# Each weight block's low-half products moved behind all its high-half products

## The chip, the cores and the metric

One Trainium2 chip, one of its cores. The metric is the device time of one execution in microseconds, as the median over runs; the kernel before took 1526.46 us (3 runs, 1524.61 to 1528.94). The kernel is written directly in the instructions of the five engines, with semaphores between them.

## What is computed

Two transformer-like blocks of two layers each run on one sequence of 256 tokens and 1024 features in fp32, batch 1. Cut to what matters:

```python
def first_block(x, ...):                      # layers 0 and 1
    for layer in range(2):
        xn = rmsnorm(h, norm1[layer])
        u, q, k, v, g_pool, g_attn = split(xn @ w_in[layer])
        merged = sigmoid(g_pool) * (pool(u) @ w_a[layer]) + sigmoid(g_attn) * (attention(q, k, v) @ w_b[layer])
        h = h + merged @ w_o[layer]
        a, gval = split(rmsnorm(h, norm2[layer]) @ w_up[layer])
        h = h + (gelu(conv3(a)) * gval) @ w_down[layer]
    return rmsnorm(h, norm_f)

def second_block(x, ...):                     # layers 2 and 3
    # layer 2: mixer of a gated linear recurrence (hgrn2) and a state-space layer (s5)
    # layer 3: latent attention (mla); both followed by the same conv feed-forward with silu
    ...
```

The weights come to some 261 MB in fp32 and each is used once, against 256 tokens. Every product `x @ w` is asked for at nearly fp32 accuracy.

## The kernel before

**Split products.** TensorE multiplies in fp32r, which keeps fewer bits than fp32. Each operand is therefore split into a high part (the value rounded to fp32r) and a low part (the rest), and a product is the sum of three: `w_hi * x_hi`, `w_hi * x_lo` and `w_lo * x_hi`. The three accumulate in the same place of PSUM.

**Blocks.** All weights are cut into 248 blocks of up to 128 x 2048 fp32 (1 MB), the list `PLAN`. A block covers 256 or 512 output columns and `kc` chunks of 128 input features, mostly 256 columns and 8 chunks. For each block i four engines work in turn, all in the order of `PLAN`:
- SyncE's queue loads the block from HBM to `raw[i % 4]` once `mm_done` tells that block i - 4 is finished.
- ScalarE rounds it to `w_hi[i % 3]` (line 1045) and gives `w_hi_ready`; it waits for the landing and for `mm_done` of block i - 3.
- VectorE subtracts, `w_lo = raw - w_hi`, in the place of `raw` (line 1406), and gives `w_lo_ready`.
- TensorE runs the block's matmuls and gives `mm_done` with the last.

**Two loops on TensorE.** `gemm(i, hi, lo, chunks_at, dst, middle)` runs a block with matmuls of 256 columns (kind "f": weights stationary, tokens moving) or of up to 512 (kind "t": tokens stationary, weights moving); its matmul is line 559. `gemm_halves(i, both, chunks_at)` serves the feed-forward stages (22 "up" blocks and 12 "down" blocks a layer): there the high and the low part of the activations lie side by side, so one wide matmul of 512 columns makes both products with `w_hi`, and one of 256 columns, a half, makes the product with `w_lo`; its matmul is line 588. Both loops begin with a wait for `w_lo_ready` of the block. For each output tile of 128 columns they go through the chunks, and for each chunk through its two or three products. Block 0 has a wait of its own, since it comes in two halves.

**Activations in pairs.** Between two stages h is normalised and split chunk by chunk: when the last block of a stage has given two chunks of its result, VectorE adds them to h (lines 1463 to 1473), ScalarE makes the high part (line 1070, or 1058), and VectorE the low part (line 1429 in `feed`, line 1415 in `lo`), which gives `x_ready`. A stage's first block waits for `x_ready` four times, for chunks 0, 2, 4 and 6 (`BY_PAIR`), each at the first matmul that uses the chunk. Since the last pair comes late, both loops then run in two parts:

```python
parts = [range(b.kc)]
if 6 in todo:
    parts = [range(0, 6), range(6, 8)]
for part in parts:
    for off, _, pairs, c0, n, _ in b.tiles:
        for k in part:
```

The first part takes chunks 0 to 5 of every tile, the second chunks 6 and 7 of every tile.

**What sets the order.** Nothing is scheduled by a program; each engine has its instructions in the order written here, and TensorE takes its matmuls in order. `middle` marks the two blocks in the output projection of layer 2 that signal in their middle.

Of the kernel before, what the change touches and what calls it, by code (L numbers as in the profile page):

```python
# [14 lines left out]
P = 128  # L15
S = 256
# [24 lines left out]
BANK = 512  # L41
# [167 lines left out]
def two_blocks_kernel(nc, a):  # L209
    ctx = ExitStack()  # L210
    with ctx:
# [58 lines left out]
        low = tile("low", r_att + 8 * K, [P, 2, 2, S])  # L270
# [107 lines left out]
        w_hi_ready, w_lo_ready = sem("w_hi_ready"), sem("w_lo_ready")  # L378
        mm_done = sem("mm_done")
# [133 lines left out]
        def _(pe):  # L513
            me = Side(pe, None)

            def gemm(i, hi, lo, chunks_at=(), dst=G, middle=False):
# [4 lines left out]
                wl = w_lo[i % RAW][:, 0:b.used].rearrange("p (c n) -> p c n", c=b.kc)  # L521
                if i:
                    pe.wait_ge(w_lo_ready, i + 1)
                else:
                    pe.wait_ge(w0_lo_half, 1)
                if b.freed:
                    pe.wait_ge(read_out, b.freed)
                todo = dict(chunks_at)
                mm = None

                parts = [range(len(b.tiles[0][2]))]
# [33 lines left out]
            def gemm_halves(i, both, chunks_at=()):  # L565
# [3 lines left out]
                wl = w_lo[i % RAW][:, 0:b.used].rearrange("p (c n) -> p c n", c=b.kc)  # L569
                pe.wait_ge(w_lo_ready, i + 1)  # L570
                if b.freed:
                    pe.wait_ge(read_out, b.freed)
                todo = dict(chunks_at)
                dst, mm = out_banks(b), None
                parts = [range(b.kc)]
                if 6 in todo:
                    parts = [range(0, 6), range(6, 8)]
                for part in parts:
                    for off, _, pairs, c0, n, _ in b.tiles:
                        for k in part:  # L580
                            wc, xc = pairs[k]
                            if xc in todo:
                                me.take(*todo.pop(xc))
                            wide = (dst[:, off:off + BANK], wh[:, wc, c0:c0 + P], both[:, xc, :, :])
                            half = (dst[:, off:off + S], wl[:, wc, c0:c0 + P], both[:, xc, 0, :])
                            fresh, end = b.start and k == 0, b.stop and k == len(pairs) - 1
                            for m, (out, lhs, rhs) in enumerate((half, wide) if end else (wide, half)):
                                mm = pe.matmul(out, lhs, rhs, start=fresh and m == 0, stop=end and m == 1,  # L588
                                               skip_group_check=True)
                me.give(mm, mm_done)  # L590
# [1842 lines left out]
```

## Time and profile before

| | |
|---|---|
| median of 3 runs | 1526.46 us (1524.61 to 1528.94) |
| the profiled execution | 1528.17 us, of which the span from first to last instruction is 1526.4 us |
| instructions | 24848, of them 10676 matmuls |
| TensorE busy | 1495.3 us, 98% of the span |
| VectorE busy | 1109.8 us, 73% |
| ScalarE busy | 770.3 us, 50% |
| GpSimd busy | 472.0 us, 31% |
| read from HBM | 261.30 MB, 176 GB/s over the span |
| mean granted clock of TensorE | 0.993 of 2.4 GHz |

Busy time is the union of the spans of an engine's instructions. Matmuls are pipelined: one of 256 columns is shown with 0.28 us and the next starts 0.12 us later, so a pace is read from the starts, or from a long stretch divided by its count. An idle gap of TensorE is counted from the end of that modelled span. PE is TensorE, DVE VectorE, ACT ScalarE, POOL GpSimd; L588 is line 588.

### The profile page before, as it was taken

The numbers are of one execution on the slowest core, as the hardware profiler recorded it, in microseconds if no ns is written. First come the engines' busy times: TensorE is split into PE (matmuls) and PEld (weight loads), VectorE is DVE, ScalarE is ACT, GpSimd is POOL, SyncE is SP. The second block draws the span as 40 slices with busy tenths as digits, with TensorE's granted clock in tenths as the row PEclk, the third lists the DMA queues.
The fourth block names the chain that finished last, engine by engine and source line by source line (L and its number), as shares of the span: only waits on it lengthen the run. The fifth ranks groups of instructions, "written<-read, shape, count | busy, mean of one in ns | idle before, by whom it ended". The sixth has DMA issues, their size and how long they took to land.

```text
span 1526.4 us, 24848 instructions
## 1 busy us (share of the span) xinstructions
PE 1495.3 (98%) x10676; PEld 1362.0 (89%) x10676; DVE 1109.8 (73%) x1170; ACT 770.3 (50%) x871; POOL 472.0 (31%) x288
## 2 busy tenths in 40 slices
PE   7999999999999999999999999999999999899997
PEld 6899999988887999999888889988888888888886
DVE  6656666788778647666888566968987578688863
ACT  6333453656543334544665447356655444566542
POOL 1203400145597607000254723002443000134510
PEclk9999999999999999999999999999999999999999
DMA  6575345555556564366455453335555533355552
GB/s 243 190 219 194 122 163 189 179 182 191 179 184 257 188 228 164 132 235 248 170 190 194 152 179 139 140 111 171 188 194 179 182 126 126 114 190 189 179 191 76
DMA packets 48345, 269.72 MB, mean 177 GB/s; under 512 B 11467, under 2 KB 14795, under 8 KB 19180
## 3 DMA queue, kind: packets, MB, share of 16 engines
q1 hardware_dynamic: 48236, 268.13, 49.8%
q8 instruction: 84, 1.38, 0.4%
q14 instruction: 25, 0.20, 0.0%
HBM read 261.30 MB, written 6.82 MB: 176 GB/s over the span
## 4 chain that ended last, share of the span: by engine, by line
PE 92%; DVE 4%; ACT 2%; issue 1%; DMA 1%; SPq 0%; DVEq 0%; ACTq 0%
PE gemm L559 35%; PE gemm L588 33%; PE aux L588 16%; DVE w_lo L1406 1%; ACT w_hi L1045 1%; PE aux L610 1%; PE gemm L984 1%; PE aux L559 1%; PE gemm L669 1%; DMA raw<-in_weights 1%; PE aux L786 0%; PE gemm L671 0%; PE aux L646 0%; PE aux L659 0%; PE aux L682 0%
## 5 line engine op out<-in xcount | busy, mean ns | idle before, releaser
L1406 DVE TENSOR_TENSOR w_lo<-raw,w_hi 128x2048 fp32r<-128x2048 f32 (+3 forms) x247 | 577.5, 2341 | 197.6 <-ACT w_hi L1045 194.8
L1045 ACT ACTIVATE w_hi<-raw 128x2048 fp32r<-128x2048 f32 (+3 forms) x247 | 458.7, 1858 | 331.8 <-PE gemm L559 214.9
L559 PE MATMUL gemm<-x_two,w_hi 128*128 128x256 f32 x1952 | 355.1, 284 | 0.0
L559 PEld LDWEIGHTS gemm<-x_two,w_hi 128*128 128x128 f32 x1952 | 304.3, 192 | 0.7
L559 PE MATMUL gemm<-x_two,w_lo 128*128 128x256 f32 x976 | 276.1, 283 | 0.0
L588 PE MATMUL gemm<-x_two,w_hi 128*128 128x512 f32 x672 | 234.6, 399 | 0.0
L2098 POOL TENSOR_TENSOR tmp<-tmp 128x512 f32<-128x512 f32 x24 | 36.4, 1518 | 498.8 <-ACT tmp L1072 480.2
L559 PEld LDWEIGHTS gemm<-x_two,w_lo 128*128 128x128 f32 x976 | 187.0, 192 | 0.0
L588 PE MATMUL gemm<-y_two,w_hi 128*128 128x512 f32 x528 | 185.5, 397 | 0.0
L588 PE MATMUL gemm<-x_two,w_lo 128*128 128x256 f32 x672 | 174.9, 281 | 0.0
L2218 POOL TENSOR_TENSOR cv<-cv,rstd 128x512 f32<-128x512 f32 x44 | 116.6, 2649 | 178.2 <-ACT cv L1124 178.2
L588 PE MATMUL gemm<-y_two,w_lo 128*128 128x256 f32 x528 | 144.2, 281 | 0.0
L2221 POOL TENSOR_TENSOR y_two<-cv,y_two 128x512 fp32r<-128x512 f32 x44 | 109.3, 2484 | 108.1 <-ACT y_two L1104 108.1
L588 PEld LDWEIGHTS gemm<-x_two,w_hi 128*128 128x128 f32 x672 | 122.1, 188 | 23.1
L588 PE MATMUL aux<-x_two,w_hi 128*128 128x512 f32 x384 | 135.8, 398 | 0.0
L588 PEld LDWEIGHTS gemm<-x_two,w_lo 128*128 128x128 f32 x672 | 126.9, 189 | 7.8
L588 PEld LDWEIGHTS gemm<-y_two,w_hi 128*128 128x128 f32 x528 | 98.1, 188 | 21.2
L1501 DVE SCALAR_TENSOR_TENSOR cv<-ar,par,cv 128x255 f32<-128x255 f32 (+1 forms) x176 | 110.2, 666 | 6.2 <-ACT cv L1118 4.7
L588 PEld LDWEIGHTS gemm<-y_two,w_lo 128*128 128x128 f32 x528 | 99.7, 189 | 2.1
L588 PE MATMUL aux<-x_two,w_lo 128*128 128x256 f32 x384 | 100.0, 281 | 0.0
L559 PE MATMUL gemm<-w_hi,x_two 128*128 128x512 f32 (+1 forms) x256 | 77.0, 381 | 7.7 <-DVE x_two L1429 4.2
L1100 ACT ACTIVATE low<-gemm 128x512 f32<-128x512 f32 x56 | 33.4, 597 | 97.5 <-PE gemm L588 97.5
(373 smaller groups left out, 2737.6 us busy)
## 6 DMA issues: line engine op xcount, KB each, us to landing
raw<-in_weights SPq DMA_DIRECT2D x223, 1024.0 KB, 4.8
raw<-in_weights SPq DMA_DIRECT2D x16, 768.0 KB, 4.3
raw<-in_weights SPq DMA_DIRECT2D x6, 512.0 KB, 3.7
raw<-in_weights SPq DMA_DIRECT2D x4, 576.0 KB, 3.6
s_inputs<-s_made SPq DMA_DIRECT2D x1, 2048.0 KB, 10.5
s_outputs<-s_cw SPq DMA_DIRECT2D x1, 2048.0 KB, 12.4
s_v<-s_inputs SPq DMA_DIRECT2D x1, 2048.0 KB, 9.3
s_cw<-s_outputs SPq DMA_DIRECT2D x1, 2048.0 KB, 10.8
```

What stands on the lines that cost most here:

```text
L559: mm = pe.matmul(out, lhs, rhs, start=fresh and m == 0, stop=end and m == 2, skip_group_check=True)
L588: mm = pe.matmul(out, lhs, rhs, start=fresh and m == 0, stop=end and m == 1, skip_group_check=True)
L610: mm = pe.matmul(A[:, o:o + S], ones[:, :], by_class(src[:, c, :]) if classes else src[:, c, :], start=c == 0, stop=c == count - 1, skip_g ...
L669: pe.matmul(G[:, o:o + P], va[:, t, n], pt[:, t, :], start=t == 0, stop=False, skip_group_check=True)
L984: mm = pe.matmul(G[:, o:o + S], lhs, rhs, start=c == 0 and t == 0 and m == 0, stop=c == DC - 1 and m == 2, skip_group_check=True)
L1045: me.give(act.activation(w_hi[i % SPL][:, 0:n], raw[i % RAW][:, 0:n], ACT.Copy), w_hi_ready)
L1100: me.give(act.activation(low[:, k % 2, :, :], halves_of(psum(i + k))[1], ACT.Copy), low_ready)
L1406: me.give(v.tensor_tensor(w_lo[i % RAW][:, 0:n], raw[i % RAW][:, 0:n], w_hi[i % SPL][:, 0:n].bitcast(F32), ALU.subtract), w_lo_ready)
L1501: ins = v.scalar_tensor_tensor(out=c[:, t, o0:o1], in0=x[:, t, o0 + sh:o1 + sh], scalar=vec(f"conv{k}.{n}", 2 * j + t), in1=c[:, t, o0:o1] ...
L2098: me.give(g.tensor_tensor(out, x, y, op), s)
L2218: me.give(g.tensor_tensor(c, c, scale, ALU.mult), act_scaled)
L2221: me.give(g.tensor_tensor(yl[:, 2 * j:2 * j + 2, :], c, yh[:, 2 * j:2 * j + 2, :].bitcast(F32), ALU.subtract), y_ready)
```

## The change

In `gemm` (except blocks 0 and 1 and the two `middle` blocks) and in `gemm_halves` the block begins with a wait for `w_hi_ready`. It then goes through all tiles and chunks with the products that use `w_hi`, waits for `w_lo_ready`, and goes through all tiles and chunks again with the product that uses `w_lo`. The waits for pairs of activations stand at the first matmul that uses the chunk, as before; the division into two parts is gone in the changed branches. In `gemm_halves` the last wide matmul of a tile stays behind the tile's halves where the block ends an accumulation. `mo_chunk` keeps its order.

```diff
--- before.py
+++ after.py
@@ -519,7 +519,10 @@
                 b = PLAN[i]
                 wh = w_hi[i % SPL][:, 0:b.used].rearrange("p (c n) -> p c n", c=b.kc)
                 wl = w_lo[i % RAW][:, 0:b.used].rearrange("p (c n) -> p c n", c=b.kc)
-                if i:
+                lows_last = i > 1 and not middle
+                if lows_last:
+                    pe.wait_ge(w_hi_ready, i + 1)
+                elif i:
                     pe.wait_ge(w_lo_ready, i + 1)
                 else:
                     pe.wait_ge(w0_lo_half, 1)
@@ -527,6 +530,28 @@
                     pe.wait_ge(read_out, b.freed)
                 todo = dict(chunks_at)
                 mm = None
+                if lows_last:
+                    for low in (False, True):
+                        if low:
+                            pe.wait_ge(w_lo_ready, i + 1)
+                        for off, kind, pairs, c0, n, t in b.tiles:
+                            o = (b.bank * BANK if b.banks else 0) + off
+                            out, tok = dst[:, o:o + (S if kind == "f" else n)], slice(t * P, (t + 1) * P)
+                            for k, (wc, xc) in enumerate(pairs):
+                                if xc in todo:
+                                    me.take(*todo.pop(xc))
+                                fresh = b.start and k == 0 and off % BANK == 0 and not low
+                                end = b.stop and k == len(pairs) - 1 and low
+                                if kind == "f":
+                                    high = [(wh[:, wc, c0:c0 + P], hi[:, xc, :]), (wh[:, wc, c0:c0 + P], lo[:, xc, :])]
+                                    rest = [(wl[:, wc, c0:c0 + P], hi[:, xc, :])]
+                                else:
+                                    high = [(hi[:, xc, tok], wh[:, wc, c0:c0 + n]), (lo[:, xc, tok], wh[:, wc, c0:c0 + n])]
+                                    rest = [(hi[:, xc, tok], wl[:, wc, c0:c0 + n])]
+                                for m, (lhs, rhs) in enumerate(rest if low else high):
+                                    mm = pe.matmul(out, lhs, rhs, start=fresh and m == 0, stop=end, skip_group_check=True)
+                    me.give(mm, mm_done)
+                    return
 
                 parts = [range(len(b.tiles[0][2]))]
                 if 6 in todo and b.kc == DC:
@@ -567,26 +592,28 @@
                 b = PLAN[i]
                 wh = w_hi[i % SPL][:, 0:b.used].rearrange("p (c n) -> p c n", c=b.kc)
                 wl = w_lo[i % RAW][:, 0:b.used].rearrange("p (c n) -> p c n", c=b.kc)
-                pe.wait_ge(w_lo_ready, i + 1)
+                pe.wait_ge(w_hi_ready, i + 1)
                 if b.freed:
                     pe.wait_ge(read_out, b.freed)
                 todo = dict(chunks_at)
                 dst, mm = out_banks(b), None
-                parts = [range(b.kc)]
-                if 6 in todo:
-                    parts = [range(0, 6), range(6, 8)]
-                for part in parts:
+                for low in (False, True):
+                    if low:
+                        pe.wait_ge(w_lo_ready, i + 1)
                     for off, _, pairs, c0, n, _ in b.tiles:
-                        for k in part:
-                            wc, xc = pairs[k]
+                        for k, (wc, xc) in enumerate(pairs):
                             if xc in todo:
                                 me.take(*todo.pop(xc))
                             wide = (dst[:, off:off + BANK], wh[:, wc, c0:c0 + P], both[:, xc, :, :])
                             half = (dst[:, off:off + S], wl[:, wc, c0:c0 + P], both[:, xc, 0, :])
                             fresh, end = b.start and k == 0, b.stop and k == len(pairs) - 1
-                            for m, (out, lhs, rhs) in enumerate((half, wide) if end else (wide, half)):
-                                mm = pe.matmul(out, lhs, rhs, start=fresh and m == 0, stop=end and m == 1,
-                                               skip_group_check=True)
+                            if not low:
+                                if not end:
+                                    mm = pe.matmul(*wide, start=fresh, stop=False, skip_group_check=True)
+                                continue
+                            mm = pe.matmul(*half, start=False, stop=False, skip_group_check=True)
+                            if end:
+                                mm = pe.matmul(*wide, start=False, stop=True, skip_group_check=True)
                 me.give(mm, mm_done)
 
             def mean_square(chunks, outs):
```

On TensorE, at the first block of the mixer's output projection of layer 0 (`ph` and `pl` are the high and low part of its activations; a number behind `w_hi` or `w_lo` is the buffer), the order before begins like this:

```order
L559 MATMUL gemm<-ph,w_hi_54 128x256 [waits x_ready,read_out,w_lo_ready]
L559 MATMUL gemm<-pl,w_hi_54 128x256
L559 MATMUL gemm<-ph,w_lo_57 128x256
L559 MATMUL gemm<-ph,w_hi_54 128x256
L559 MATMUL gemm<-pl,w_hi_54 128x256
L559 MATMUL gemm<-ph,w_lo_57 128x256
L559 MATMUL gemm<-ph,w_hi_54 128x256 [waits x_ready]
```

Three matmuls serve a chunk, the next wait for a pair comes after six, and the fourth such wait (chunk 6) comes after 36. The same place now:

```order
L552 MATMUL gemm<-ph,w_hi_54 128x256 [waits x_ready,read_out,w_hi_ready]
L552 MATMUL gemm<-pl,w_hi_54 128x256
L552 MATMUL gemm<-ph,w_hi_54 128x256
L552 MATMUL gemm<-pl,w_hi_54 128x256
L552 MATMUL gemm<-ph,w_hi_54 128x256 [waits x_ready]
L552 MATMUL gemm<-pl,w_hi_54 128x256
L552 MATMUL gemm<-ph,w_hi_54 128x256
L552 MATMUL gemm<-pl,w_hi_54 128x256
L552 MATMUL gemm<-ph,w_hi_54 128x256 [waits x_ready]
L552 MATMUL gemm<-pl,w_hi_54 128x256
L552 MATMUL gemm<-ph,w_hi_54 128x256
L552 MATMUL gemm<-pl,w_hi_54 128x256
```

Two matmuls serve a chunk, and the row behind these twelve carries the fourth wait. The low products follow behind both tiles.

On TensorE, at the first up block of the feed-forward stage of layer 0 (`x_two` holds both parts of the activations; `aux` is the PSUM tile it writes), the end of the first part before, from the last matmuls of chunk 5 in the second tile:

```order
L588 MATMUL aux<-x_two,w_hi_55 128x512
L588 MATMUL aux<-x_two,w_lo_57 128x256
L588 MATMUL aux<-x_two,w_hi_55 128x512 [waits x_ready]
L588 MATMUL aux<-x_two,w_lo_57 128x256 x2
L588 MATMUL aux<-x_two,w_hi_55 128x512 x2
L588 MATMUL aux<-x_two,w_lo_57 128x256 x2
L588 MATMUL aux<-x_two,w_hi_55 128x512
```

The wait for the last pair stands in front of the last eight matmuls of 32. The whole block now:

```order
L612 MATMUL aux<-x_two,w_hi_55 128x512 [waits x_ready,w_hi_ready]
L612 MATMUL aux<-x_two,w_hi_55 128x512
L612 MATMUL aux<-x_two,w_hi_55 128x512 [waits x_ready]
L612 MATMUL aux<-x_two,w_hi_55 128x512
L612 MATMUL aux<-x_two,w_hi_55 128x512 [waits x_ready]
L612 MATMUL aux<-x_two,w_hi_55 128x512
L612 MATMUL aux<-x_two,w_hi_55 128x512 [waits x_ready]
L612 MATMUL aux<-x_two,w_hi_55 128x512 x7
L614 MATMUL aux<-x_two,w_lo_57 128x256 [waits w_lo_ready]
L614 MATMUL aux<-x_two,w_lo_57 128x256 x7
L616 MATMUL aux<-x_two,w_hi_55 128x512
L614 MATMUL aux<-x_two,w_lo_57 128x256 x8
```

The same wait stands behind six matmuls, and one more wide matmul (line 616) ends the block. The other engines and the queues keep their order.

## Rows read from the trace of the kernel before

**Rows 1.** The page: TensorE's busy time, and its granted clock in 40 slices

```profile
PE 1495.3 (98%) x10676; PEld 1362.0 (89%) x10676; DVE 1109.8 (73%) x1170; ACT 770.3 (50%) x871; POOL 472.0 (31%) x288
PEclk9999999999999999999999999999999999999999
```

**Rows 2.** Waits of TensorE: us in total, times, longest

```profile
PE gemm L559 <- DVE x_two L1429: 4.2, 2, 4.0
...
PE gemm L559 <- DVE w_lo L1657: 2.5, 1, 2.5
```

**Rows 3.** Timeline near 1043 us: start, us, instruction; subtraction, then the block's first matmul

```profile
1039.88 3.38 DVE L1406 TENSOR_TENSOR w_lo<-raw,w_hi 128x2048 fp32r<-128x2048 f32 x1
...
1043.47 0.58 PE L588 MATMUL gemm<-x_two,w_hi 128*128 128x512 f32 x1
```

**Rows 4.** Chain that ended last: start, us, what, count of instructions

```profile
59.71 75.06 PE gemm L559 x624
...
336.22 11.28 PE gemm L588 x64
...
465.56 10.90 PE gemm L559 x48
...
1162.26 30.84 PE gemm L588 x176
...
1208.40 15.30 PE gemm L588 x88
...
1257.59 5.46 PE gemm L559 x24
```

**Rows 5.** Timeline, TensorE: first matmul of six stages, and one released by activations

```profile
255.76 0.28 PE L559 MATMUL gemm<-ph,w_hi 128*128 128x256 f32 x1
...
278.80 0.40 PE L588 MATMUL aux<-x_two,w_hi 128*128 128x512 f32 x1
...
915.58 0.40 PE L559 MATMUL gemm<-x_two,w_hi 128*128 128x256 f32 x2
...
1037.15 0.40 PE L588 MATMUL aux<-x_two,w_hi 128*128 128x512 f32 x1
...
1223.54 0.40 PE L559 MATMUL gemm<-x_two,w_hi 128*128 128x256 f32 x2
...
1326.41 0.40 PE L588 MATMUL aux<-xb_two,w_hi 128*128 128x512 f32 x1
...
1332.28 0.50 PE L588 MATMUL aux<-xb_two,w_hi 128*128 128x512 f32 x1 [1.47 <-DVE xb_two L1429]
```

**Rows 6.** Timeline, VectorE: the last pair of activations for the same six stages

```profile
258.48 0.69 DVE L1415 SCALAR_TENSOR_TENSOR pl<-tmp,ph 128x512 fp32r<-128x512 f32 x1 [1.11 <-ACT ph L1058]
...
282.02 0.88 DVE L1429 SCALAR_TENSOR_TENSOR x_two<-h,par,x_two 128x256 fp32r<-128x256 f32 x2 [1.04 <-ACT x_two L1070]
...
918.24 0.88 DVE L1429 SCALAR_TENSOR_TENSOR x_two<-h,gg,x_two 128x256 fp32r<-128x256 f32 x2 [1.05 <-ACT x_two L1070]
...
1039.08 0.88 DVE L1429 SCALAR_TENSOR_TENSOR x_two<-h,par,x_two 128x256 fp32r<-128x256 f32 x2 [1.05 <-ACT x_two L1070]
...
1226.21 0.88 DVE L1429 SCALAR_TENSOR_TENSOR x_two<-h,par,x_two 128x256 fp32r<-128x256 f32 x2 [1.05 <-ACT x_two L1070]
...
1331.34 0.88 DVE L1429 SCALAR_TENSOR_TENSOR xb_two<-h,par,xb_two 128x256 fp32r<-128x256 f32 x2 [1.04 <-ACT xb_two L1070]
```

**Rows 7.** Stretches: us, busy time by engine (count), granted clock, DMA share, GB/s

```profile
1256.80:1263.60 6.80, 6.01 (x27) 5.95 (x27) 4.62 (x6) 0.45 (x1) 0.00 (x0) 0.50 0.13 53
1263.60:1340.00 76.40, 69.32 (x479) 63.33 (x479) 57.38 (x117) 39.91 (x74) 4.41 (x3) 1.00 0.38 132
```

**Rows 8.** Timeline, TensorE: first matmul behind a gap [idle before, who ended it]

```profile
1257.59 0.77 PE L559 MATMUL gemm<-xb_two,w_hi 128*128 128x256 f32 x2 [2.81 <-DVE v L1981]
...
1290.61 0.48 PE L926 MATMUL aux<-rx,cst 128*128 128x256 f32 x1 [1.60 <-DVE x_two L2071]
```

## The prediction

> **What bounds the kernel now.** I read the page first, then the waits of TensorE, then the chain of work that ended last, and last the timeline around single blocks. The page shows TensorE busy 98% of the span at the full granted clock, 2.4 GHz, in nearly every slice [rows 1]: the time is the sum of its matmuls, and only what changes their number, their pace or the gaps between them can move it. The waits say who is waited for. The one row with the low half of the weights, `w_lo`, is that of line 1657, which is block 0 (2.5 us, once), and block 0 keeps its old order [rows 2]. I then set the end of each block's `w_lo` subtraction beside the first matmul of that block for each of the 242 blocks that change. It is ahead everywhere; the closest place is the second block of the third feed-forward stage (layer index 2), where the subtraction ends at 1039.88 + 3.38 = 1043.26 us and the first matmul starts at 1043.47 us [rows 3]. So the wait that the change takes off the block's start ends last nowhere. **It is worth nothing here**: 0.00 us, with an upper bound of one 2.3 us subtraction for each block that would otherwise come late, and none does.
>
> **What the change costs or gives, part by part.** The number of matmuls and weight loads stays the same, no engine but TensorE has a row in another place, and each block hands over its result after its last matmul as before, so buffers, weight transfers, ScalarE's rounding and VectorE's subtraction keep their distance to TensorE. Two things are left: the order of the shapes inside a block, and the place at which a block asks for its activations.
>
> *Pace.* Stretches of the chain give the pace of each shape at full clock [rows 4]. 624 matmuls of 256 columns took 75.06 us, 0.1203 each; 48 of 512 columns took 10.90 us, 0.2271 each. Where wide and half alternate, 32 pairs took 11.28 us, 0.3525 a pair, in the up blocks, and 44 pairs 15.30 us, 0.3477, in late down blocks. The two shapes by themselves would give 0.3474 a pair. Grouped, a block runs wides behind wides and halves behind halves, which are the two pure stretches, so I take 0.3474. In the 84 up blocks that are not the first of their stage that is 84 x 16 x 0.0051 = 6.9 us less; the early down blocks are at 30.84 us for 88 pairs, 0.3505, and I add 1 us for them over the four stages: **-8 us**. The bounds: 0, if what slows the pairs in the up blocks slows pure rows there too, and -9.
>
> Against the trace stands a rule of the Trainium skill, "TensorE: Matmul & The Clock Gate", section "Back-to-back issue gap": the warm gap of a matmul is N/2.4 ns plus 2.5 ns, by its columns alone, whatever ran before. By it the order is worth 0 and the sum would be 8 us longer than mine. The trace does not agree in size (0.1203 for 256 columns against an estimate of 0.109 from that formula) nor in kind, as the same pair took 0.3525 and 0.3477 [rows 4].
>
> *Activations.* Where a stage begins, its first block waits for its eight chunks of activations in four pairs, and the last pair, chunks 6 and 7, comes out of the last block of the stage before. The old code had a cover for that: it did chunks 0 to 5 of both tiles, all products, and only then touched chunk 6. The new code does tile 0 through all eight chunks, high products only, so it asks for chunk 6 after 12 matmuls of 256 columns (1.44 us) or 6 wides (1.36 us) instead of 36 matmuls (4.33 us) or 12 pairs (4.23 us). TensorE takes its matmuls in order, so all of tile 1 and all low products, which could run, queue behind that wait. When the pair lands, there remain 36 matmuls, 36 x 0.1203 = 4.33 us, or 10 wides and 16 halves, 10 x 0.2271 + 16 x 0.1203 = 4.20 us. A released matmul starts 0.06 us after VectorE's instruction ends (1331.34 + 0.88 = 1332.22, then 1332.28) [rows 5, 6]. From block starts [rows 5] and the ends of the last pair [rows 6]:
> - first block of the mixer's output projection: start 255.76, pair at 259.17, resumes 259.23, ends 263.56; before 255.76 + 5.77 = 261.53. Cost 2.03. Twice, both mixers with the same distances: 4.06.
> - first up block of layers 0 and 1: start 278.80, pair at 282.90, ends 282.96 + 4.20 = 287.16; before 278.80 + 16 x 0.3525 = 284.44. Cost 2.72, twice: 5.44.
> - first `eu` block: 915.58, pair at 919.12, ends 923.51 against 921.35: 2.16.
> - first up block of layer 2: 1037.15, pair at 1039.96, ends 1044.22 against 1042.79: 1.43.
> - first `mp` block: 1223.54, pair at 1227.09, ends 1231.48 against 1229.31: 2.17.
> - first up block of layer 3: it waits already before (1.47 us idle); the pair at 1332.22 leaves 4.20 us of work instead of 4 x 0.3525 = 1.41: 2.79.
>
> Sum **+18.0 us**. Nothing downstream absorbs it: after each of these blocks TensorE is again the engine that all others wait for, or (`mp`) the latent chain starts from this block's result. The other waits for activations (pool, wa, glu, eo, uk, uq, down) sit on a block's first chunk or on chunks that landed microseconds earlier, so they cost 0.
>
> *Clock.* The stalls are new gaps in a dense stream, and the trace shows gaps that the clock answered. It stood at 0.50 (1.2 GHz) from 1256.8 to 1263.6 us [rows 7], and TensorE had sat idle 2.81 us up to 1257.59 [rows 8]. After 1.60 and 1.47 us idle [rows 5, 8] it stayed at 1.00 [rows 7]. What a fall takes is read from the block behind the 2.81 us: 24 matmuls of 256 columns took 5.46 us on the chain [rows 4] where 24 x 0.1203 = 2.89 would do, so 2.6 us. The new stalls in the measure of those rows, where a matmul of 256 columns counts as busy for 0.28 us though the next follows after 0.12 [rows 5], so 0.16 less than the time lost: 4.35 us once (layer 3), 2.6 us twice (layers 0 and 1), 1.9 to 2.0 us four times, 1.35 us once. By the nearest rows the first falls, the two of 2.6 are close to the 2.81 that fell, the four of 1.9 to 2.0 are nearer to 1.60, where nothing fell, and the last is below it. I take three falls: **+7.8 us**; bounds one fall, 2.6, and seven, 18.2.
>
> **The sum.** 0 - 8 + 18.0 + 7.8 = +17.8 us. The profiled execution took 1528.17 us with a span of 1526.4; the median of the timed runs is 1526.46, 1.7 below it, and a difference in the span carries over: 1526.5 + 17.8 = **1544 us**.
>
> **The rivals.**
> - *The clock hardly answers.* Stalls as above, one fall or none: 1526.5 + 10 + 0 to 2.6 = 1536.5 to 1539. For it: only the stall of 4.35 us is longer than the gap of 2.81 us that a fall followed. Against: two more are within 0.2 us of it.
> - *The pace does not gain*, as the rule above would have it: 1544 + 8 = 1552. Against it: the pure stretches hold 0.1203 and 0.2271 beside busy VectorE, ScalarE and POOL too.
> - *The clock falls at nearly every stall*, six or seven times: 1536.5 + 15.6 to 18.2 = 1552 to 1555. Against it: the 1.60 us row.
> - *The change does not do what the order says, or the cover is elsewhere.* If the last pairs came a block's length sooner, the stalls would vanish and the pace alone would stand. They cannot: the pair's add waits for the previous block's last matmul. If half of the stalls' sum went to slack that I do not see and the clock held, the time would be 1526.5 - 8 + 9 = 1527.5, no change.
> - *Faster, by the pace.* The 2112 pairs of the four feed-forward stages are the place, the gap between two matmuls of the same shape the price. If grouping brought a pair from about 0.351 under 0.351 - 18/2112 = 0.342, it would pay for the stalls with the clock held; at the skill's formula, an estimate of 0.325, the time would be near 1490. Against it: both pure stretches exist and sum to 0.347, so it would need a pace that no stretch here has.
>
> **How the numbers follow.** Forecast (two to four falls, pace gained) 0.45; the clock hardly answers 0.20; no pace gain 0.13; nearly every stall falls 0.11; no change 0.07; faster 0.04. A measurement of this kernel tells about 0.3%, 4.6 us, from no change: 1522 to 1531. So slower 0.89, same 0.07, faster 0.04. The range reaches from 1533, below the case without falls, to 1554, the no-gain case with three falls and most of the seven-fall case; it leaves out the last two cases and the tail of the seven falls.
>
> **What would show it.** In the trace after, the waits of TensorE must have rows on the activations' subtraction (lines 1429 and 1415 of before) at eight places, of 1.3 to 4.4 us, near 19 us in all with the 1.5 us that were there, and none on `w_lo`. Up blocks other than the first should take 5.56 us instead of 5.64. The granted clock should show stretches at 0.50 right behind the stalls of layers 3, 0 and 1. I am wrong if the stalls are there and the time does not follow (something else absorbs them), if pairs stay at 0.3525, or if `w_lo` appears among the waits, which would mean that the removed wait was worth something or has come back in the middle of the block: there the subtraction has some 3 us of high products as further lead (14 x 0.2271).

## The result and the profile after

The changed kernel took **1547.05 us** (median of 4 runs, 1546.31 to 1547.34); the kernel before, beside it, 1526.17 (4 runs). The ratio is **1.0133, 95% interval 1.0117 to 1.0148**: slower by about 21 us, inside the predicted range of 1533 to 1554. The profiled execution took 1547.21 us, its span is 1545.4 against 1526.4.

The page of the kernel after: busy time of TensorE, its granted clock in 40 slices, and the engines' shares of the chain that ended last. They answer to [rows 1].

```profile
PE 1497.7 (97%) x10676; PEld 1370.5 (89%) x10676; DVE 1111.7 (72%) x1170; ACT 771.6 (50%) x871; POOL 473.1 (31%) x288
PEclk9999999999999999999999999999999999999999
PE 86%; DVE 7%; ACT 4%; DMA 1%; issue 1%; SPq 0%; DVEq 0%; ACTq 0%
```

The slices of 39 us hide half-clock stretches of 3 us; they must be looked for one by one. That VectorE and ScalarE now hold 11% of the chain is the first sign that TensorE waits for something computed.

The waits of TensorE after (us in total, times, longest), to be read against [rows 2]:

```profile
PE aux L612 <- DVE x_two L1456: 6.5, 3, 2.6
PE gemm L584 <- DVE x_two L1456: 4.5, 2, 4.3
PE aux L612 <- DVE xb_two L1456: 4.3, 1, 4.3
PE gemm L552 <- DVE x_two L1456: 4.0, 2, 2.0
PE gemm L552 <- DVE pl L1442: 3.7, 2, 1.9
...
PE gemm L584 <- DVE w_lo L1684: 1.9, 1, 1.9
...
PE gemm L584 <- DVE w_lo L1688: 0.2, 1, 0.2
```

Line 1456 is line 1429 of before, 1442 is 1415. The first and the last three of these five make 6.5 + 4.3 + 4.0 + 3.7 = 18.5 us, of which only 1.47, layer 3's, was there [rows 5]. The second row was there (4.2 in [rows 2]; nearly all of it one wait at the start of the program). The two rows on `w_lo` are block 0, which keeps its order.

The same eight waits one by one, from the timeline of TensorE after (start, duration, instruction, [idle before <- who ended it]), with the VectorE instruction that ends the second:

```profile
259.48 0.39 PE L552 MATMUL gemm<-ph,w_hi 128*128 128x256 f32 x1 [1.87 <-DVE pl L1442]
285.88 0.88 DVE L1456 SCALAR_TENSOR_TENSOR x_two<-h,par,x_two 128x256 fp32r<-128x256 f32 x2 [1.04 <-ACT x_two L1097]
286.82 1.80 PE L612 MATMUL aux<-x_two,w_hi 128*128 128x512 f32 x5 [2.61 <-DVE x_two L1456]
707.08 0.38 PE L552 MATMUL gemm<-ph,w_hi 128*128 128x256 f32 x1 [1.87 <-DVE pl L1442]
734.44 0.93 PE L612 MATMUL aux<-x_two,w_hi 128*128 128x512 f32 x2 [2.62 <-DVE x_two L1456]
931.01 1.22 PE L552 MATMUL gemm<-x_two,w_hi 128*128 128x256 f32 x8 [2.00 <-DVE x_two L1456]
1054.12 1.19 PE L612 MATMUL aux<-x_two,w_hi 128*128 128x512 f32 x4 [1.32 <-DVE x_two L1456]
1241.34 0.86 PE L552 MATMUL gemm<-x_two,w_hi 128*128 128x256 f32 x5 [2.01 <-DVE x_two L1456]
1347.76 0.79 PE L612 MATMUL aux<-xb_two,w_hi 128*128 128x512 f32 x1 [4.32 <-DVE xb_two L1456]
```

They are the eight first blocks of the prediction in the order of time (`eu` and `mp` are the projections that begin the mixers of layers 2 and 3); together 18.6 us idle. The pair still leaves VectorE as late as in [rows 6], and TensorE stands in front of it.

Stretches of after (us, busy time by engine with counts, granted clock, DMA share, GB/s): behind the stalls of layers 0, 1 and 3, behind the `eu` stall, and at the place in the latent stage of [rows 7, 8], now at 1274 us:

```profile
260.36:263.77 3.41, 3.41 (x18) 3.41 (x18) 1.27 (x1) 0.00 (x0) 0.00 (x0) 0.50 0.00 0
287.67:291.08 3.41, 3.41 (x13) 2.93 (x12) 2.29 (x1) 0.44 (x1) 0.25 (x1) 0.50 0.00 0
707.51:710.92 3.41, 3.41 (x18) 3.41 (x17) 1.71 (x1) 0.00 (x0) 0.00 (x0) 0.50 0.11 46
734.82:738.23 3.41, 3.41 (x11) 2.73 (x10) 2.29 (x1) 0.90 (x1) 0.70 (x1) 0.50 0.00 0
928.70:934.00 5.30, 3.30 (x28) 3.10 (x27) 2.88 (x4) 4.93 (x9) 2.54 (x3) 1.00 0.50 185
1274.12:1277.53 3.41, 3.41 (x17) 3.41 (x17) 3.24 (x4) 0.00 (x0) 0.00 (x0) 0.50 0.02 8
1345.80:1352.63 6.83, 4.87 (x15) 4.09 (x16) 3.17 (x3) 3.23 (x4) 1.46 (x1) 0.50 0.07 26
```

Five new stretches at 0.50 (1.2 GHz), called falls below: four of 3.41 us and one of 6.83. The gap of 1.87 us idle brought one, twice; the gap of 2.00 us before `eu` brought none.

The chain after, one whole up block of layer 0 (start, us, line, count): 14 wides, 8 halves, a wide, 8 halves, a wide.

```profile
299.29 3.19 PE gemm L612 x14
302.47 0.95 PE gemm L614 x8
303.43 0.23 PE gemm L616
303.66 0.96 PE gemm L614 x8
304.62 0.24 PE gemm L616
```

It sums to 5.57 us; an alternating block took 11.28 / 2 = 5.64 [rows 4].

By differences of block starts, after minus before, the span's +19.0 us divides so:

| stretch | change, us |
|---|---|
| first blocks of the two output projections | +3.61, +3.62 |
| first up blocks of layers 0, 1, 2, 3 | +4.35, +4.40, +1.54, +5.01 |
| first `eu` and first `mp` block | +2.26, +2.25 |
| the other up blocks, four stages | -1.36, -1.39, -1.39, -1.39 |
| down blocks, four stages | -0.28, -0.69, -0.06, -0.05 |
| layer-1 mixer, where a wait for `va` of 0.96 went, and latent stage | -0.69, -0.97 |
| start and first mixer | +0.25 |

The eight first blocks make +27.0, the pace -6.6; what is left out is under 0.1. The latent stage gains because the half-clock stretch there lasted 6.83 us before and 3.41 after. Other traces below have one, the other or none there (none in the kernel without parts and in the one with only the feed-forward blocks grouped), so this row is not the edit's.

### The profile page after: what moved, and what is told of

Read it like the earlier page. It is cut to its first block, busy times and chain, and to the rows that moved or that the text cites. A ratio compares the mean times of both kernels' runs of the same rounds, so it can differ in the third digit from the quotient of the medians.

```text
span 1545.4 us, 24848 instructions
## 1 busy us (share of the span) xinstructions
PE 1497.7 (97%) x10676; PEld 1370.5 (89%) x10676; DVE 1111.7 (72%) x1170; ACT 771.6 (50%) x871; POOL 473.1 (31%) x288
## 4 chain that ended last, share of the span: by engine, by line
PE 86%; DVE 7%; ACT 4%; DMA 1%; issue 1%; SPq 0%; DVEq 0%; ACTq 0%
PE gemm L552 30%; PE gemm L612 19%; PE gemm L614 11%; PE aux L612 9%; PE aux L614 5%; DVE w_lo L1433 3%; ACT w_hi L1072 2%; PE gemm L616 2%; DMA raw<-in_weights 1%; PE aux L616 1%; PE gemm L1011 1%; PE aux L552 1%; PE gemm L584 1%; PE aux L637 1%; DVE x_two L1456 1%
## 5 line engine op out<-in xcount | busy, mean ns | idle before, releaser
L552 PE MATMUL gemm<-x_two,w_hi 128*128 128x256 f32 x1952 | 247.0, 284 | 4.0 <-DVE x_two L1456 4.0
L552 PEld LDWEIGHTS gemm<-x_two,w_hi 128*128 128x128 f32 x1952 | 238.6, 192 | 5.2 <-DVE x_two L1456 4.4
L612 PE MATMUL gemm<-x_two,w_hi 128*128 128x512 f32 x588 | 141.3, 391 | 0.0
L612 PEld LDWEIGHTS gemm<-x_two,w_hi 128*128 128x128 f32 x588 | 110.4, 188 | 22.5
L552 PE MATMUL gemm<-x_two,w_lo 128*128 128x256 f32 x976 | 127.1, 283 | 0.0
L612 PE MATMUL gemm<-y_two,w_hi 128*128 128x512 f32 x504 | 121.7, 392 | 0.0
L552 PEld LDWEIGHTS gemm<-x_two,w_lo 128*128 128x128 f32 x976 | 121.5, 192 | 0.0
L614 PEld LDWEIGHTS gemm<-x_two,w_lo 128*128 128x128 f32 x672 | 92.0, 190 | 5.0
L614 PE MATMUL gemm<-x_two,w_lo 128*128 128x256 f32 x672 | 93.9, 283 | 0.0
L612 PE MATMUL aux<-x_two,w_hi 128*128 128x512 f32 x336 | 83.7, 399 | 6.5 <-DVE x_two L1456 6.5
L612 PEld LDWEIGHTS aux<-x_two,w_hi 128*128 128x128 f32 x336 | 64.0, 192 | 20.8 <-DVE x_two L1456 7.8
L614 PE MATMUL gemm<-y_two,w_lo 128*128 128x256 f32 x528 | 70.9, 283 | 0.0
L1145 ACT ACTIVATE cv<-ar,par 128x256 f32<-128x256 f32 x88 | 47.8, 591 | 20.7 <-DVE ar L1519 20.7
```

The costliest lines, as they stand in the source:

```text
L612: mm = pe.matmul(*wide, start=fresh, stop=False, skip_group_check=True)
L614: mm = pe.matmul(*half, start=False, stop=False, skip_group_check=True)
L1145: ins = act.activation(c[:, t, :], x[:, t, :], ACT.Identity, bias=vec(f"convb.{n}", 2 * j + t), scale=vec(f"conv{centre}.{n}", 2 * j + t))
```

## The experiments

Each time is a median, with the kernel before on the same chip in the same minutes (1526 to 1527.5 us throughout).

**The cover alone, and the order alone.** Three kernels part the two things that the change does. In the first the eight first blocks go back to their two-part order and the rest stays changed:

```diff
-                lows_last = i > 1 and not middle
+                lows_last = i > 1 and not middle and not (6 in dict(chunks_at) and b.kc == DC)
...
+                if 6 in dict(chunks_at):
+                    pe.wait_ge(w_lo_ready, i + 1)
...
+                    parts = [range(0, 6), range(6, 8)]
```

> The changed kernel, but each stage's first block (the eight blocks that wait for four pairs of activations) has the order of before again: chunks 0 to 5 of both tiles with all products, then chunks 6 and 7. All other blocks keep high products first, low products last. Theory A (the loss is the lost cover at these eight blocks, 18 us of stall and some 8 us of half clock behind it): both go, the gain in pace of 6.6 us in the feed-forward stages stays, so 1526.2 - 6.6 = 1519 to 1521 us, no wait of TensorE on the activations beyond the 1.5 us in layer 3 of before, granted clock 0.993 or above. Rival B (the loss lies in every block, in the low products at its end or the second wait): above 1540 us, with the eight stalls gone.

It took 1520.59 us, ratio 0.9960 (0.9946 to 0.9973). Its first up block of layer 0 in the chain, then the first wides of the next block; and its one wait of a first block for activations, that of layer 3, which was there before the change:

```profile
279.59 5.67 PE aux L614 x32
...
286.12 3.22 PE gemm L635 x14
```

```profile
PE aux L614 <- DVE xb_two L1479: 1.8, 1, 1.8
```

The block runs through its 32 matmuls without a gap, no new stretch at 0.50 is in the trace, and the other up blocks keep their -1.33 to -1.39 a stage. All of the loss sits in the eight first blocks; what is left is a gain of 0.4%.

The converse: the new order in the eight first blocks alone.

```diff
-                lows_last = i > 1 and not middle
+                lows_last = 6 in dict(chunks_at) and b.kc == DC
...
+                if 6 not in dict(chunks_at):
+                    pe.wait_ge(w_lo_ready, i + 1)
...
```

> The opposite of e1_cover_back: the eight first blocks alone have the new order, every other block that of before. Theory A (the loss is there, and the pace elsewhere gives 6.6 us back): 1526.5 + 18 + 8 + 0.1 for each restart = 1552 to 1554 us. Rival B (the loss comes from all blocks): below 1540 us.

1553.61 us, ratio 1.0178 (1.0164 to 1.0192), as expected: the loss without the gain.

The third takes the cover away without any new order: the kernel before, with each block in one part.

```diff
-                if 6 in todo and b.kc == DC:
-                    parts = [range(0, 6), range(6, 8)]
...
-                if 6 in todo:
-                    parts = [range(0, 6), range(6, 8)]
```

> The kernel before with one edit: the division of a stage's first block into chunks 0 to 5 and 6 to 7 is taken out; the products stay in the old order (high and low alternate), the wait at a block's start stays on the subtraction. Theory A: chunk 6 is now asked for after 18 matmuls (2.17 us) or 6 pairs (2.12 us), so stalls of 1.3 us twice, 2.0 us twice, 1.4 us twice, 0.75 us and 3.75 us, at a cost of 2 x 1.31 + 2 x 2.05 + 1.44 + 0.76 + 1.45 + 2.12 = 12.5 us, and one to three falls of the clock at 1.6 to 2.2 us: 1540 to 1545 us, 1542. Rival B (low products last are what costs): 1526 us as before.

1542.35 us, ratio 1.0099 (1.0085 to 1.0113). The eight blocks cost 1.40, 2.12, 1.40, 2.11, 1.54, 0.85, 1.54 and 3.73 us in its trace, 14.7 in all. The gaps are shorter than the change's because each chunk's low product also stands in front of the wait. The last bears the one new half-clock stretch. The division into parts is the cover; the change loses it.

**The removed wait.** The changed kernel with the wait for `w_lo` back at the block's start:

```diff
-                if lows_last:
-                    pe.wait_ge(w_hi_ready, i + 1)
-                elif i:
+                if i:
                     pe.wait_ge(w_lo_ready, i + 1)
...
-                pe.wait_ge(w_hi_ready, i + 1)
+                pe.wait_ge(w_lo_ready, i + 1)
```

> The changed kernel, but each block begins with the old wait, for VectorE's subtraction, instead of the one for ScalarE's rounding; the order of the products is the new one. Theory A (the removed wait never ended last): same as the changed kernel within 1.5 us, 1547. Rival B (the earlier start is worth something and hides a part of the loss): up to 2.3 us for each block that the subtraction would hold back, 1550 us or more, and waits of TensorE on w_lo in the trace.

1549.01 us, ratio 1.0141 (1.0125 to 1.0156), against 1.0133 of the change: 2 us more as a time, but by the ratio inside each other's interval, the same. The trace decides: the only rows on `w_lo` among its waits of TensorE are block 0's two halves:

```profile
PE gemm L582 <- DVE w_lo L1682: 1.0, 1, 1.0
...
PE gemm L582 <- DVE w_lo L1686: 1.0, 1, 1.0
```

The wait that the change removes was worth nothing, as [rows 3] said.

**Where the pace comes from.** Cover kept, and only the feed-forward blocks with their wides and halves grouped; the 256-column blocks keep the old order altogether:

```diff
-                lows_last = i > 1 and not middle
+                lows_last = False
...
+                if 6 in dict(chunks_at):
+                    pe.wait_ge(w_lo_ready, i + 1)
...
```

> The cover is back at the first blocks (as e1_cover_back), and only the feed-forward blocks have their low products last; all blocks of the other loop, with matmuls of 256 or 512 columns throughout, have the old order and the old wait. Theory A (the gain is the pace of wides and halves in the feed-forward stages alone, and neither the earlier start nor the order in the other loop is worth anything): as e1_cover_back, 1520 to 1521 us. Rival B (the other loop's order or its earlier start gives a part of the 6.6 us): 1523 us or more.

1520.02 us, ratio 0.9956 (0.9942 to 0.9969), with the cover as in the first experiment: the same as there, so grouping the 256-column blocks gives nothing. This and the first beat both kernels clearly. Then, with the cover, two wides and two halves in turn instead of long rows:

```diff
-                for low in (False, True):
...
+                    for k0 in range(0, len(pairs), 2):
+                        made = []
+                        for k in (k0, k0 + 1):
...
+                        for k, wide, half in made:
```

> As e1_cover_back, but in the feed-forward blocks two wides and then two halves alternate, with the old wait, so that a block changes between the shapes half as often as before (the new order: once or twice a tile). It tells what the pace of a pair hangs on. If each change of shape costs: half of the gain, 0.3505 us a pair, 1523.5 us. If any order but strict alternation runs at the pure pace: the whole gain, 1520.5 us. If only long rows help: 1527 us.

1525.57 us, ratio 0.9990 (0.9981 to 0.9999); a stage's other up blocks gain 0.28 to 0.31 us, a fifth of what long rows give. For 336 pairs in a stage that is 0.9 ns a pair against 4.1: in the up blocks two of one shape in a row are not enough, 14 and 8 are; lengths between were not run. Why strict turn is slow there is open, and it is not slow everywhere: in the late down blocks of before it took 0.3477 a pair [rows 4], and there the new order, by block starts, takes 0.3489, a little more.

**The clock behind the gaps.** To take the clock's part out, products by zero were put before the wait for chunk 6, which keep TensorE busy through the gap and add nothing:

```diff
...
+            FILL = {("wo", 0): 15, ("wo", 1): 15, ("up_a", 0): 22, ("up_a", 1): 22, ("eu", 0): 16, ("up_a", 2): 10,
+                    ("mp", 0): 16, ("up_a", 3): 37}
+            def fill(b, out):
+                for _ in range(FILL[b.kind, b.n]):
+                    pe.matmul(out[:, 0:P], ones[:, :], zeros[:, 0:1].to_broadcast([P, P]), start=False, stop=False, skip_group_check=True)
...
+                                if xc == 6:
+                                    fill(b, dst[:, off:off + BANK])
...
```

> The changed kernel, with products by zero (128 columns, adding nothing) put in front of the wait for chunk 6 in the eight first blocks: 15 or 16 where the stall is 2.0 to 2.2 us, 22 where it is 2.8, 10 where it is 1.5, 37 where it is 4.5, each 0.112 us, some 0.3 us less than the stall. The stalls keep their length, TensorE only stays at work in them. Theory A (about 8 us of the loss are stretches at half clock that the gaps bring on): the falls behind these blocks are gone, 1547 - 8 = 1539 us. Rival B (the stalls alone are the loss): 1547 us.

1556.88 us, ratio 1.0195 (1.0181 to 1.0209), which neither theory forecast. The timeline at the first output projection shows why:

```profile
257.44 3.51 PE L522 MATMUL gemm<-zeros,ones 128*128 128x128 f32 x30
260.70 0.36 PE L562 MATMUL gemm<-ph,w_hi 128*128 128x256 f32 x1
```

Fifteen products are 30 matmuls, 0.11 us each: in fp32 each runs twice. (The 18 warm-up products at the start of the kernel before stand in its trace as 36.) TensorE takes the pairs up 0.7 to 2.3 us late, place by place. So half as many (7, 7, 11, 11, 8, 5, 8, 18):

> As e4_filled, with half as many products by zero (7 or 8, 11, 5 and 18), since each fp32 product runs as two matmuls of 0.112 us and the run before overran the stalls by 0.7 to 2.3 us each (30 matmuls ran from 257.44 to 260.70 us while the pair had landed at 259.42). Now the filling ends some 0.3 us ahead of the pair. Theory A (some 8 us of the loss are stretches at half clock behind the gaps): the falls behind the eight first blocks are gone and the ends of the stalls are where they were, 1547 - 8 = 1539 us, 1.0085 of before. Rival B (the stalls alone are the loss): 1547 us, 1.0133.

1544.87 us, ratio 1.0116 (1.0102 to 1.0130): between the two theories by the sum, as theory A by place. The gap at the first output projection, filled to 0.31 us, and the stretch behind it:

```profile
260.53 0.39 PE L562 MATMUL gemm<-ph,w_hi 128*128 128x256 f32 x1 [0.31 <-DVE pl L1454]
```

```profile
257.00:264.00 7.00, 6.69 (x57) 6.50 (x57) 4.27 (x4) 2.43 (x2) 0.00 (x0) 1.00 0.42 150
```

The clock holds 1.00 there, and the block costs 2.12 instead of 3.61 us; the others 2.82, 2.13, 2.81 for 4.35, 3.62, 4.40, and `eu`, layer 2 and `mp` 2.25, 1.53, 2.26 as they were. **The part of each cost beyond the bare stall is the clock's**: 1.5 us where 3.41 us ran at half. Layer 3 kept 4.45, with the clock held too, since its last pair landed 1.6 us later here: 7.44 us behind the block's start instead of 5.82. VectorE's last step took 1.89 us there instead of the 0.88 of [rows 6]; the reason is open.

```profile
1347.65 1.89 DVE L1468 SCALAR_TENSOR_TENSOR xb_two<-h,par,xb_two 128x256 fp32r<-128x256 f32 x2 [1.40 <-ACT xb_two L1109]
```

Without that delay layer 3's bare stall (the stall with the clock held) is 4.45 - 1.62 = 2.8 us; the two later fillings give the same. But the sum lacks these gains, because a new gap stands in small products of layer 2 that no semaphore ended, with half clock behind it:

```profile
958.70 2.54 PE L825 MATMUL aux<-up,s_v 32*128 32x64 f32 x72 [0.93 <-issue]
```

```profile
960.48:967.30 6.82, 6.82 (x63) 6.70 (x58) 4.63 (x5) 0.00 (x0) 0.00 (x0) 0.50 0.01 2
```

To be rid of it, the filling was put at the five stalls alone that had fallen (7, 7, 11, 11, 18), and the changed kernel ran beside it unedited:

> As e5_half_fill, but filled at the five first blocks alone behind which the clock fell in the changed kernel (output projections of both mixers, first up blocks of layers 0, 1 and 3); the three others stall empty. In the run before, the falls behind these five were gone (2.12 instead of 3.61 us for the first, 2.82 instead of 4.35 for the second), but the clock fell in another place, in the layer 2 mixer at 960.5 us behind a gap of 0.93 us that no semaphore ended, for 4.3 us. Theory A (the falls cost some 8 us, and that other gap is an accident of where instructions lie): without it 1539 us, with it 1543. Rival B (the clock's falls move about but their sum stays): 1545 us or more, with falls in other places.

> The changed kernel itself, unedited, on the same chip as e9_fill_five, so that the two and the kernel before are compared on one chip: 1547 us, 1.0133 of before. The profile, one more execution, tells whether the clock falls behind the same stalls each time: the stalls have the same lengths, and the places of the falls may differ.

The five fillings took 1550.03 us, ratio 1.0158 (1.0145 to 1.0172), more than theory A allowed; the changed kernel again took 1546.46, ratio 1.0130 (1.0117 to 1.0144), with its falls at the same five places. The five filled places cost 2.13, 2.80, 2.11, 2.81 and 4.25 with the clock held. But the two unfilled gaps of 2.00 us now fell, and the gap in the small products was larger, 1.49 us:

```profile
925.38 4.15 PE L561 MATMUL gemm<-x_two,w_hi 128*128 128x256 f32 x20 [2.00 <-DVE x_two L1467]
...
959.89 1.42 PE L824 MATMUL aux<-up,s_v 32*128 32x64 f32 x24 [1.49 <-issue]
...
1243.13 4.16 PE L561 MATMUL gemm<-x_two,w_hi 128*128 128x256 f32 x20 [2.00 <-DVE x_two L1467]
```

```profile
925.95:929.36 3.41, 3.41 (x18) 3.41 (x17) 2.29 (x1) 3.41 (x8) 1.60 (x3) 0.50 0.03 10
...
1243.39:1246.80 3.41, 3.41 (x18) 3.41 (x18) 2.29 (x1) 1.02 (x1) 0.82 (x1) 0.50 0.00 0
```

Twenty matmuls took 4.15 us where a pace of 0.12 would give 2.4. `eu` and `mp` cost 3.74 and 3.75, as the output projections do when they fall. The falls had moved, as rival B has it; whether the other gap is an accident the next runs tell.

**The gap that no semaphore ends.** In the traces the 16 KB reads of the instruction queue come every 257 TensorE instructions on average (weight loads and matmuls; 84 reads for 21610 in the changed kernel), and the gap ends 1.31 to 1.36 us behind one of them:

| kernel | instructions more, ahead of the place | read lands, us | TensorE goes on, us | later by |
|---|---|---|---|---|
| e4_filled | 360 | 963.96 | 965.27 | 1.31 |
| e5_half_fill | 176 | 957.34 | 958.70 | 1.36 |
| e9_fill_five | 144 | 958.54 | 959.89 | 1.35 |

The small products are 512 instructions in 7.1 us, the densest place of the program. If the place of the read among them makes the gap, tiny products at the start, in TensorE's wait for its first weights, must bring and remove it:

```diff
                 pe.matmul(A[:, 0:P], ones[:, :], ones[:, :], start=True, stop=True)
+            for k in range(36):
+                pe.matmul(A[0:32, 0:32], ones[0:32, 0:32], ones[0:32, 0:32], start=True, stop=True)
```

> The changed kernel with 36 tiny products (32 columns, 144 TensorE instructions) behind the warm-up at the start, where TensorE waits 2.46 us for its first weights anyway; no filling at the stalls. In the three filled kernels a gap stood in the small products of layer 2 that no semaphore explains (0.93 us in e5_half_fill, 1.49 us in e9_fill_five). The trace's instruction queue read 16 KB there, and TensorE went on 1.36 us and 1.35 us after that read had landed; the reads come every 257 TensorE instructions, and e9_fill_five had 144 more instructions ahead of that place than the changed kernel. Theory 1, the place of the read in the program makes the gap: the same 144 here bring it back, 1 to 1.8 us at the small products, with a half-clock stretch behind it, and the time is 1546.5 + about 5 = 1550 to 1553 us. Theory 2, the filling itself makes it: no gap there, time as the changed kernel, 1545.5 to 1548 us.

> e5_half_fill (eight waits half filled) with 20 tiny products (80 instructions) more at the start: with its own 176 that makes 256 ahead of layer 2's small products, about one whole distance between two instruction reads, so that the reads stand there as in the changed kernel. Theory 1, the place of the read: no gap and no half-clock stretch in the small products, so 4.3 us less than e5_half_fill's 1544.87: 1540 to 1541.5 us, which is the stalls of 18 us and the pace without falls. Theory 2, the filling makes the gap: 1544 to 1546 us with the gap as it was.

The shift alone (144 instructions, no filling) took 1554.7 us (1550.8 to 1558.15), ratio 1.0187, and its trace has the gap:

```profile
962.92 3.34 PE L815 MATMUL aux<-up,s_v 32*128 32x64 f32 x68 [1.37 <-issue]
```

The time is a little above the 1550 to 1553 of theory 1: the mixer of layer 2 took 5.8 us more than before, where about 5 was reckoned. The read landed at 961.61, 1.31 us before. The half-filled kernel with 80 more (256 in all; 20 products in the same loop) took **1541.61 us**, ratio 1.0102 (1.0087 to 1.0117): the same small products run through, 3.42 us for 116 of them, and no new stretch at 0.50 is left:

```profile
954.78 3.42 PE L827 MATMUL aux<-up,s_v 32*128 32x64 f32 x116
```

It is the place of the instruction read. Counted in the traces, the gap has the same number of weight loads and matmuls ahead of it, 14018, in e5_half_fill, e9_fill_five and the shifted kernel, and exactly 256 more in e4_filled. That is 323 to 395 instructions into the 512 of the small products; in the changed kernel and in the last one steps of 256 from there fall 243 and 499 into them, and no gap stands at either. The Trainium skill ("Runtime: NRT & Kernel Launch", section "Instruction fetch mechanics") has blocks of 16 KiB, 256 instructions, and the trace agrees (256 between the gaps' places, 257 between reads on average); it calls the cost of a boundary mostly hidden, which these three kernels and the shifted one do not bear out at this place.

The last kernel is also the experiment that the filling was for: the stalls and the pace without falls. 1541.61 is 5.4 us below 1547.05; of the 8.3 us of falls, 1.4 went to layer 3, whose last pair came later (4.15 us for its block where the bare stall is 2.8), and about 1 to the stretch in the latent stage, which lasted 6.83 us here and 3.41 in the changed kernel. With every stall filled and the read out of the way the falls are gone and the time with them, which rival B of the five fillings, a sum that stays, does not allow.

## Why the prediction was right, point by point

- **What bounds.** TensorE's matmuls and gaps; the removed wait is worth 0. Right, shown by the kernel with the old wait.
- **Pace, -8.** Right in kind, a little large: -5.5 in the up blocks and -1.1 in the down blocks, -6.6. The mis-sized term is the wide in a row: 14 wides are 3.19 us, 0.228 each, not the 0.2271 of the pure stretch; the half is 0.119. An up block takes 5.57 us, not 5.56. By the Trainium skill's formula ("TensorE: Matmul & The Clock Gate", "Back-to-back issue gap") the pace goes by the columns alone and grouping gives nothing. That section of the Trainium skill gives the formula for an isolated matmul and has the spacing in a stream set by the weight loads too; the prediction left this out when it called the formula a rule. The up blocks of before, after and of the two-by-two kernel give three paces to the same matmuls, 0.3525, 0.3484 (4.1 ns less) and 0.3516 (0.9 ns less) a pair, so here the measurement decides against it. The rival "pace does not gain" falls. What slows strict turn in the up blocks is open.
- **Activations, +18.0.** Right to about a tenth in each place. By place the predicted costs were 2.03, 2.72, 2.16, 1.43, 2.17 and 2.79; without falls the traces show 2.12, 2.80, 2.25, 1.54, 2.25 and, with the delay of its pair taken off, 2.8: the first five 0.1 more each, of which a first matmul at 0.39 instead of 0.28 us behind the gap is the likely part. All eight places and their idle times (18.6 us for "near 19") came as put down.
- **Clock, three falls at 2.6 = +7.8.** The total is nearly right, 8.3, its parts are not; that they add up is luck. Five fell, not three, and those of 3.41 us cost 1.5 to 1.6 each; only the one of 6.83 us behind layer 3 cost about 2.2. That this price is the clock's and nothing else's shows where the layer-1 output projection did not fall: with the same stall, unfilled, it cost 2.12 to 2.13 instead of 3.62. The latent stage says the same: against traces with no stretch at half there, 3.41 us cost 1.4 and 6.83 us cost 2.4. Two steps failed and made up for each other: the price was read from one stretch, and that was a long one of 6.8 us [rows 7]; and the stalls were sorted by idle time against 1.60 and 2.81 us. Idle time does not sort them. A gap of 1.87 us fell in the layer-1 output projection of the changed kernel, twice measured, and did not in three others (old wait, first blocks alone, shift alone). A gap of 2.00 us before `eu` fell in one of five kernels that have it unfilled, that before `mp` in two. The 2.6 us gaps fell wherever they stood unfilled in a profiled execution. The two gaps of 1.9 us in the kernel without parts did not fall, nor did the 1.92 us left in layer 3 by the half filling. What decides between 1.87 and 2.01 us is open, so a sum with a price for each fall cannot say in advance how many there will be.
- **The rivals.** "The clock hardly answers" (1536.5 to 1539) and "falls at nearly every stall" (1552 and more) are the two sides of what did happen: five of eight. "Faster, by the pace" would need 0.342 a pair; 0.3484 came. "No change" would need slack that covers the stalls; there is none, as the eight blocks pass on the whole 27 us.

## What to carry to other kernels

Before products are put in another order, look for what the old order covered: here 36 matmuls stood between a block's start and its latest operand, 12 after. A reorder that groups shapes can be had without that, by leaving the blocks that wait for late operands as they are: 1520 us, better than either kernel. And a kernel edited by some hundred instructions should be looked at everywhere, not only at the edit, since gaps that belong to no semaphore can move with it.

## What the runs showed of the hardware

- Behind an idle of 1.87 to 2.01 us TensorE's clock sometimes fell to 1.2 GHz and sometimes not, in the same place of nearly the same program; the stretches at half behind the stalls lasted 3.41 or 6.83 us, and the shorter cost 1.5 us of work. Behind 2.6 us it fell in all ten cases.
- In the up blocks the same matmuls of 512 and 256 columns took 0.3525 us a pair in strict turn, 0.3516 two by two, 0.3484 in rows of 14 and 8; in late down blocks strict turn took 0.3477. What makes the difference is open.
- An fp32 product of 128 columns runs as two matmuls of 0.11 us.
- A dense run of small matmuls can outrun its instructions: TensorE stood for 0.5 to 1.5 us and went on 1.31 to 1.36 us after the 16 KB read had landed; 144 instructions more at the start of the program brought such a gap 950 us later, 256 more ahead of the place did not.
